# Two-layer hybrid encoder with 32 experts: scatter and gather moved between the gate and up products, and a tenth weight slot

### What does this kernel compute?

```python
def _hier_moe(h, wg, bg, we, be, w1, w3, w2):       # 256 tokens, 32 experts, top 2 within one group
    ...
    def expert_block(args):
        xblk, e = args
        return (jax.nn.silu(xblk @ w1[e]) * (xblk @ w3[e])) @ w2[e]
    yb = lax.map(expert_block, (xb, blk_e)).reshape(p_len, d) * w_buf[:, None]
    out = jnp.zeros((t + 1, d), h.dtype).at[tok_buf].add(yb)[:t]
    return out.reshape(bsz, s, d)

def reference(x, ...):
    for l in range(DEPTH):                          # 2 layers
        h = _rmsnorm(x, attn_norm_w[l])
        ...                                         # three token mixers and their output product
        x = x + merged @ w_out[l]
        x = x + _hier_moe(_rmsnorm(x, ffn_norm_w[l]), ...)
    return _rmsnorm(x, final_norm_w)
```

### What was edited?

The scatter of the last job and the gather for the next stand between the gate product and the up product, in this order; only in the very first job they stay behind the up product. When the residual has been put into PSUM, the room of x and hT (16 KB a partition) is a tenth slot: it is filled once in each layer, with the gate matrix of expert 3, before SyncE waits for the count of jobs. TensorE reads expert 3's gate from there. Slot 0, free after the gate product of expert 0, is filled with the gate of expert 6 in place of that of expert 3, and is not refilled after expert 3. For this the first two passes of the loops of TensorE and SyncE are written out.

```diff
+    tenth = nc.alloc_sbuf_tensor_at("tenth_slot", [P, 4096], F32, offset=start_of["x_sb"])
...
-    m_land = [sem(f"expert_landed{n}") for n in range(3 * SETS)]
+    m_land = [sem(f"expert_landed{n}") for n in range(3 * SETS + 1)]
...
-            dst = expert_slot(n).rearrange("p (o c f) -> p o c f", o=1, c=KC)
+            dst = (tenth[:, :] if n == 3 * SETS else expert_slot(n)).rearrange("p (o c f) -> p o c f", o=1, c=KC)
...
-            with eng.Fori(0, N_EXPERTS // SETS) as i:
+            for i in range(apart):
+                for k in range(SETS):
+                    of_expert(i, k)
+            with eng.Fori(apart, N_EXPERTS // SETS) as i:
...
+                sp.wait_ge(h_xn, NT)
+                sp.wait_ge(h_kept, 1)
+                load_expert(sp, l, SETS, 3 * SETS)
                 sp.wait_ge(h_nb, 1)
...
-                def refill(i, k, load):
+                def refill(i, k, load, gate=True):
                     count(i, k)
-                    sp.wait_ge(m_gate, sp.snap(ended))
-                    load(i, 3 * k)
+                    if gate:
+                        sp.wait_ge(m_gate, sp.snap(ended))
+                        load(i, 3 * k)
                     sp.wait_ge(m_gu, sp.snap(ended))
...
-                with sp.Fori(0, N_EXPERTS // SETS - 1) as i:
+                def next_but_one(i, n):
+                    load_expert(sp, l, (i + 2) * SETS if n == 0 else (i + 1) * SETS + n // 3, n)
+
+                for k in range(SETS):
+                    refill(0, k, next_but_one)
+                for k in range(SETS):
+                    refill(1, k, next_expert, gate=k > 0)
+                with sp.Fori(2, N_EXPERTS // SETS - 1) as i:
...
-                residual(3)
+                residual(3).then_inc(h_kept, 1)
...
                     for u in range(2):
-                        pe.wait_ge(m_land[3 * k + u], landing)
+                        from_tenth = k == 0 and u == 0 and isinstance(i, int) and i == 1
+                        if from_tenth:
+                            pe.wait_ge(m_land[3 * SETS], 16)
+                        elif k == 0 and u == 0:
+                            pe.wait_ge(m_land[0], max(i * 16, 16) if isinstance(i, int) else pe.snap(i * 16))
+                        else:
+                            pe.wait_ge(m_land[3 * k + u], landing)
                         for c in range(KC):
                             for g in range(4):
-                                ins = pe.matmul(bank_b[32 * g:32 * g + 32, u * P:(u + 1) * P], xg[:, c], w[:, u, c, g],
+                                ins = pe.matmul(bank_b[32 * g:32 * g + 32, u * P:(u + 1) * P], xg[:, c], spare[:, c, g] if from_tenth else w[:, u, c, g],
                                                 start=(c == 0), stop=(c == KC - 1))
                         ins.then_inc((m_gate, m_gu)[u], 1)
-                    gather(pe.snap(J + 1))
-                    pe.wait_ge(m_selwT, J)
-                    pe.wait_ge(m_y, J)
-                    scatter()
+                        if u == (1 if isinstance(i, int) and i == 0 and k == 0 else 0):
+                            pe.wait_ge(m_selwT, J)
+                            pe.wait_ge(m_y, J)
+                            scatter()
+                            gather(pe.snap(J + 1))
...
-                jobs(pe, job)
+                jobs(pe, job, apart=2)
```

More of the change, by code:

```diff
@@ L136, in encoder_trunk @@
     hT = sb("hT", KC * SEQ)
+    assert start_of["hT"] == start_of["x_sb"] + 4 * NT * D_MODEL
+    tenth = nc.alloc_sbuf_tensor_at("tenth_slot", [P, 4096], F32, offset=start_of["x_sb"])
     xn = sb("xn", NT * D_MODEL)
@@ L1725, in encoder_trunk @@
         wd = [expert_slot(3 * k + 2).rearrange("p (c n) -> p c n", c=4) for k in range(SETS)]
+        h_kept = sem_again("h_residual_kept", "e_x_spread")
         def gate_up(k):
@@ L1730, in gate_up, with jobs @@
             return pair.rearrange("p (u c g f) -> p u c g f", u=2, c=KC, g=4)
-        def jobs(eng, body):
+        def jobs(eng, body, apart=0):
             J = eng.alloc_register(f"jobs{l}")
@@ L1861, in residual @@
                 def residual(q):
-                    pe.matmul(ps[q][:, :].rearrange("p (t n) -> p t n", t=NT), ident, X[:, :, q * 256:(q + 1) * 256], start=True, stop=True)
+                    return pe.matmul(ps[q][:, :].rearrange("p (t n) -> p t n", t=NT), ident, X[:, :, q * 256:(q + 1) * 256], start=True, stop=True)
                 for q in range(3):
@@ L1902, in job @@
                     w = gate_up(k)
+                    spare = tenth[:, :].rearrange("p (c g f) -> p c g f", c=KC, g=4)
                     for u in range(2):
-                        pe.wait_ge(m_land[3 * k + u], landing)
+                        from_tenth = k == 0 and u == 0 and isinstance(i, int) and i == 1
[5 more added lines that the diff above has]
+                            pe.wait_ge(m_land[3 * k + u], landing)
                         for c in range(KC):
                             for g in range(4):
-                                ins = pe.matmul(bank_b[32 * g:32 * g + 32, u * P:(u + 1) * P], xg[:, c], w[:, u, c, g],
+                                ins = pe.matmul(bank_b[32 * g:32 * g + 32, u * P:(u + 1) * P], xg[:, c], spare[:, c, g] if from_tenth else w[:, u, c, g],
                                                 start=(c == 0), stop=(c == KC - 1))
                         ins.then_inc((m_gate, m_gu)[u], 1)
-                    gather(pe.snap(J + 1))
-                    pe.wait_ge(m_selwT, J)
-                    pe.wait_ge(m_y, J)
-                    scatter()
+                        if u == (1 if isinstance(i, int) and i == 0 and k == 0 else 0):
[3 more added lines that the diff above has]
+                            gather(pe.snap(J + 1))
                     pe.wait_ge(m_hid, J)
```

### What did one profiled run look like?

How to read it: one execution, slowest core, us unless ns; L and a number is a source line. 1 busy time by engine, 2 the same in 40 slices (tenths; PEclk the granted TensorE clock), 3 DMA queues, 4 the chain that set the end, 5 groups by cost and what they waited for, 6 DMA issues and landing times. The chain is left out here.

```text
span 1648.4 us, 46417 instructions
## 1 busy us (share of the span) xinstructions
PE 1322.1 (80%) x19424; PEld 1018.9 (62%) x19425; DVE 669.1 (41%) x1620; ACT 465.6 (28%) x948; POOL 117.8 (7%) x106
## 2 busy tenths in 40 slices
PE   6998899988866676667889989998889776666765
PEld 5786777775644454445567777877666554444543
DVE  6657757654211111111276668565622211111112
ACT  3445546432100000000045455444501100000001
POOL 2002430000000000000010025200000000000000
PEclk9998899999989999998999989999999999999998
DMA  9531016487999999999974210354889999999996
GB/s 302 207 143 52 1 36 221 162 348 267 427 429 427 429 428 428 429 429 428 420 267 173 102 52 2 119 188 170 350 327 429 429 428 428 429 428 428 428 428 278
DMA packets 76724, 490.22 MB, mean 297 GB/s; under 512 B 12879, under 2 KB 15463, under 8 KB 52071
## 3 DMA queue, kind: packets, MB, share of 16 engines
q1 hardware_dynamic: 76646, 489.16, 73.0%
HBM read 488.09 MB, written 1.05 MB: 297 GB/s over the span
## 5 line engine op out<-in xcount | busy, mean ns | idle before, releaser
L1907 PE MATMUL ps<-ring,arena 128*32 128x128 f32 x5760 | 209.0, 308 | 153.8 <-DMA ring<-in_expert_w_up_dram 95.0
L1907 PEld LDWEIGHTS ps<-ring,arena 128*32 128x32 f32 x5760 | 182.0, 124 | 175.5 <-DMA ring<-in_expert_w_up_dram 104.1
L2070 DVE COPY arena<-ps 128x256 f32<-128x256 f32 x68 | 28.9, 425 | 329.8 <-PE ps L1880 329.7
L1982 ACT ACTIVATE arena<-ps 128x128 f32<-128x128 f32 x66 | 18.3, 277 | 484.6 <-PE ps L1907 484.6
L1907 PE MATMUL ps<-arena 128*32 128x128 f32 x2688 | 92.1, 296 | 67.6 <-DMA arena<-in_expert_w_up_dram 42.4
L1907 PEld LDWEIGHTS ps<-arena 128*32 128x32 f32 x2688 | 79.6, 119 | 77.8 <-DMA arena<-in_expert_w_up_dram 46.4
L460 POOL TENSOR_TENSOR small<-small,cst 128x8 f32<-128x8 f32 (+1 forms) x21 | 27.7, 1320 | 1253.3 <-DVE small L705 462.3
L1696 DVE TENSOR_TENSOR w_low<-ring,w_high 128x512 fp32r<-128x512 f32 x128 | 86.8, 705 | 50.2 <-ACT w_high L1627 50.2
L1627 ACT ACTIVATE w_high<-ring 128x512 fp32r<-128x512 f32 x128 | 78.7, 634 | 85.7 <-PE ps L1564 68.8
L1925 PE MATMUL ps<-ring,arena 128*32 128x256 f32 x1440 | 87.6, 382 | 5.2 <-DMA ring<-in_expert_w_down_dram 3.1
L1880 PE MATMUL ps<-xn,arena 128*32 128x256 f32 x1088 | 85.0, 435 | 5.9 <-DVE arena L2065 5.7
(11 more groups left out here) (351 smaller groups left out, 2448.0 us busy)
## 6 DMA issues: line engine op xcount, KB each, us to landing
ring<-in_expert_w_gate_dram SPq DMA_DIRECT2D x44, 2048.0 KB, 41.8
ring<-in_expert_w_up_dram SPq DMA_DIRECT2D x44, 2048.0 KB, 40.6
ring<-in_expert_w_down_dram SPq DMA_DIRECT2D x44, 2048.0 KB, 40.6
ring<-in_w_in_dram SPq DMA_DIRECT2D x28, 2048.0 KB, 8.5
arena<-in_expert_w_gate_dram SPq DMA_DIRECT2D x20, 2048.0 KB, 41.8
arena<-in_expert_w_up_dram SPq DMA_DIRECT2D x20, 2048.0 KB, 40.9
arena<-in_expert_w_down_dram SPq DMA_DIRECT2D x20, 2048.0 KB, 40.7
ring<-in_w_out_dram SPq DMA_DIRECT2D x4, 2048.0 KB, 7.8
```

The source lines that it names most:

```text
L1907: ins = pe.matmul(bank_b[32 * g:32 * g + 32, u * P:(u + 1) * P], xg[:, c], w[:, u, c, g], start=(c == 0), stop=(c == KC - 1))
L2070: v.tensor_copy(rows, bank_a[:, 0:256]).then_inc(m_rows, 1)
```

### How fast was the old version?

| | |
|---|---|
| time, median of 3 (lowest to highest) | 1653.12 us (1648.83 to 1657.19) |
| profiled execution, own time / span | 1650.25 / 1648.4 us |
| granted TensorE clock, mean | 0.938 |
| PE busy | 1322.1 us (80%), 19424 instructions |
| DVE / ACT busy | 669.1 us (41%) / 465.6 us (28%) |
| HBM read | 488.09 MB, 297 GB/s over the span |
| line 1907 (gate and up products), idle before, ring / arena | 153.8 / 67.6 us |

### What was expected?

The prediction took the experts to be bound by weight transfers at 426 GB/s, 14.7 us an expert. From 1653.1 us it subtracted 9.8 (tenth slot) and 2.8 (new order), giving 1640.5; it predicted 1641 us, range 1635 to 1649.

### Did it help?

The kernel needs nearly the same time, 0.44% less.

| | before | with the change |
|---|---|---|
| time, median of the first timing | 1653.12 us (1648.83 to 1657.19, 7 runs) | 1644.85 us (1640.19 to 1648.34, 7 runs) |
| ratio to before, 95% interval | | 0.9956 (0.9942 to 0.9970) |
| the same kernel timed again, on another occasion | 1650.92 us (23 runs) | 1649.42 us (1644.31 to 1653.17, 12 runs), ratio 0.9994 (0.9981 to 1.0007) |
| span of the profiled execution | 1648.4 us | 1641.4 us; of the second trace 1648.6 us |

What follows compares the result with a forecast made beforehand.

Steps and rivals of the forecast that it cites:

- 4.9 us a layer from one matrix loaded ahead: Both expert layers: from expert 6 on, every matrix lands 4.9 us earlier; 2 x 4.9 = 9.8 us gained.
- 1.4 us a layer at the last down product: Last job of each layer: down product starts as its matrix lands, not behind gather and scatter; 2.8 us in all.
- As should colder code in the written-out passes: Written-out passes of the expert loops: colder code should be hidden, as jobs stay under 14.7 us; no cost counted.
- The step before it: Expert jobs in the new order: a job waiting for no weights grows from 9.7 to about 12 us, hidden under 14.7.
- The tenth transfer itself: Just before each layer's first job: one 2 MB transfer fits where the DMA engines move only 21 and 7 GB/s.
- The queue keeps work throughout: Weight transfers of both layers: the queue never runs dry, so from expert 6 on the 4.9 us lead is kept.
- The rival of the prediction: Expert jobs: stalls make them say 15.2 us, TensorE becomes the bound, 32 us minus 12.6, near 1672 us; slower given 0.05.

### Why the prediction kept its range and was wrong in its sum

The prediction said 1641 us, 12.6 us under before by its sum: 4.9 us a layer from one matrix loaded ahead, and 1.4 us a layer at the last down product. The first timing gave 1644.85 us against 1653.12, 7 to 8 us under before, inside the stated range. That the number fell into the range was in part luck. A second timing of the same kernel gave 1649.42 us against 1650.92, a ratio of 0.9994 (0.9981 to 1.0007), and 5.0 of the 7.0 us between the first two traces lie ahead of the first expert, where both kernels do the same and TensorE had the half clock for 41.0 us in one and 23.9 us in the other. The two expert stages (from the matmul that ends the routing to the last scatter), all that the change touches, became 2.5 us shorter in one trace and 3.3 us in the other. The sum was four to five times too large.

**The main cause: written-out passes bring code through the DMA engines that carry the weights.** The change writes out two passes of TensorE's loop so that one job can read the tenth slot. That is 11 more pieces of code of 16 KB in each layer, fetched when the DMA engines are full. The sixteen parts of a matrix, which land one by one and of which the last one counts, then land further apart: in the changed kernel the last down matrices had 5.4 and 4.3 us (second trace 5.1 and 5.5) between first and last part, before 2.4 and 1.8. That cost 2.5 to 3.7 us of the 4.9 us of lead in each layer. With these passes written out and nothing else changed the last gate matrix landed 1.4 and 1.8 us later than before in the two layers, the time from first to last sixteenth of a matrix grew from 2.3 and 1.8 to 4.5 and 4.0 us, and the kernel took 1656.15 us, 0.22% (0.07% to 0.37%) more than before. With four passes written out in the changed kernel the spread was 6.6 and 7.2 us, and the last gate landed 1.8 to 3.5 us later than with two. The other way round, a tenth slot that needs no further code (it holds the gate of expert 30, whose job stands behind the loop anyway) brought the last matrices 3.2 and 3.3 us ahead and shortened the two stages by 6.5 us, with the old order of the jobs; it took 1646.51 us, 0.27% (0.12% to 0.43%) less than before.

The total traffic hardly changes: 22 pieces are 0.36 MB, under 1 us at 426 GB/s. The spread grows while the pieces come, from 42 to about 117 us after the routing with two passes and to 193 us with four, and in the 200 us and more behind them it stays almost as it is. The reading that fits is this: a piece is one packet, so it holds up one engine, none of the sixteen has idle time to catch up in a full stretch, and the slowest sets the landing. It is an inference from the spread; which engine each piece took, the trace doesn't show. Nor does it show why the spread grew again over the last experts of a layer, in layer 0 of the kernels with two written-out passes by 0.8 to 1.6 us at the very last down matrix; before, it was 0.7 us in layer 1 and nothing in layer 0.

**The other terms of the lost lead.** In the two layers the 4.9 us went as follows. In layer 0 the first refill came 2.1 us late (see below), so experts 4 and 5 landed 2.1 us later than before; the first part of the last down matrix then led by 3.1 and 3.0 us in the two traces, and the larger spread left 0.0 and 0.2 us. In layer 1 the new order lost 1.3 us: expert 2 has two jobs there, the queue runs dry, and while it fills again the refill of the up slot comes 4.3 us after that of the gate slot instead of 1.6, since scatter and gather stand between. The DMA engines moved 356 GB/s there instead of 430. With the old order put back and all else as changed nothing was lost at this point, and with the new order alone 0.5 us. The first part then led by 3.7 us (5.7 in the second trace, where the queue happened to be refilled 1.7 us earlier than before), and the larger spread left 1.2 and 2.0 us.

**The step that failed.** "As should colder code in the written-out passes [be hidden]" looked at the wrong engine. TensorE has slack there: a job grew from 9.8 to 10.8 us (12 were forecast), and 14.7 us were free. The DMA engines, which were the bound, had none. The step before it, that the longer jobs of the new order are hidden because they stay under 14.7 us, held while the queue was full and failed for 1.3 us where it had run dry. The Trainium skill ("Runtime: NRT & Kernel Launch", "Instruction fetch mechanics") says that each engine fetches its code in blocks of 16 KiB through a DMA queue of its own. The 16 KB packets of the code queue in these traces agree. It also calls the cost of a block boundary mostly hidden; here the weights landed 1.4 and 1.8 us later for it, and the measurement decides.

**The tenth transfer itself: right in place, too large in size.** It ran in the gap as forecast: 274 and 400 GB/s where 21 and 7 had been. In layer 0, though, the first refill behind it was issued 14.3 us after the routing instead of 12.3. Between the two stand 16 small parameter loads for the next layer, and SyncE got through them more slowly beside the big transfer: the one for the next layer's expert norm weights kept it for 1.83 us, before for 0.58. The three other kernels with the tenth slot that were tried, and the second trace of the change, have this delay too (13.5 to 14.1 us); the two without it have 11.5 and 12.0. In layer 1, with one load in this place, there is none in the change. "The queue keeps work throughout" was wrong for layer 1: expert 2 has two jobs there, the refill of its gate slot is issued 42 us after the routing, and until then the queue runs dry, before and after. The dry queue costs the lead nothing as such, but makes it hang on TensorE's pace at that point, which is how the new order came to cost 1.3 us.

**The last job: right in layer 1, given back in layer 0.** In layer 1 the last down product started 0.13 us after its matrix had landed instead of 1.53, a gain of 1.40 us, as forecast. The new order alone did the same in both layers (0.14 instead of 1.5 us). In layer 0 the change lost it again. The up product of the last job stood still for 1.79 us in the middle (1.08 in the second trace), and the down product then ran at a clock of 0.66 and took 2.86 us instead of 1.93 (3.51 in the second trace). The standstill begins 438.1 us after the routing, and a piece of code is on its way from 437.4 us on; that it was the cause is not shown. With the last down matrix landing at 442.6 us as before, layer 0's stage stayed at 447.0 us in both traces.

**The rival of the prediction**, that the longer jobs exceed 14.7 us and make TensorE the bound, near 1672 us, did not come: 10.8 us a job.

**What stays open.** The terms of the lost lead come from one or two traces of each kernel. With the tenth slot, the written-out passes and the old order the kernel took 1646.44 us, 0.27% (0.08% to 0.45%) less than before, the same as the one without further code, although its stages were 4.0 us shorter and not 6.5; so in the whole time the price of the code shows only where the passes were written out alone. And the two timings of the change, 0.9956 and 0.9994, are further apart than their intervals allow; the start of the expert stage, which goes with the half clock ahead of it, lay about 5 us apart in single executions, but why one series had more luck than the other was not found.

### What carries over to other kernels?

When transfers set the pace, count code as a transfer: a loop body written out is fetched anew while it is full, and its small bytes set the sixteen parts of the matrices behind them further apart, at the end of a layer by 2.1 us and more, and later matrices carry this on. Put the special case into a job that has code of its own already, here behind the loop; the same slot then gave 6.5 us of stage time, with 3.2 and 3.3 us of earlier landings, where the written-out one gave 4.0 us with the old order and 2.5 to 3.3 us with the new one, by one or two traces each. Where a queue can run dry, a reordering that releases a slot later is not hidden, even if the jobs are shorter than the transfers. And where a gain is below half a per cent, compare the stage that was changed, from one common event to another, before believing a difference of whole times.

### What did the runs show of the hardware?

- Sixteen parts of one 2 MB matrix land up to 7.2 us apart in a full stretch (four passes written out, layer 1), and in the middle of such a stretch the distance stays as it is until the queue runs dry: before, it went from 2.4 to 1.1 us at the dry point in layer 1, and later matrices followed at 4.9 us each.
- TensorE's loop over three jobs fetched no code in its later passes: before, one piece in the 110 us of layer 0 from 36.5 us after the routing, and 11 when the passes were written out. In these traces what it ran for the first time in a layer was fetched, and what it repeated was not.
- The time at half clock ahead of the first expert, where all kernels do the same, took one of three values in eight traces: 23.9 us, with the expert stage starting at 373.1 and 373.5 us, 34.1 us with 375.9 to 377.4, and 41.0 us with 378.3 and 378.5.
